# The last expert's up and down matrices in the slots of gate 14 and up 14, and its activation ahead of the first total's gate

**Profiler page.** How to read it: one execution, slowest core, us unless ns; L and a number is a source line. 1 busy time by engine, 2 the same in 40 slices (tenths; PEclk the granted TensorE clock), 3 DMA queues, 4 the chain that set the end, 5 groups by cost and what they waited for, 6 DMA issues and landing times. The chain is left out here.

```text
span 946.2 us, 19909 instructions
## 1 busy us (share of the span) xinstructions
PE 884.3 (93%) x8641; PEld 442.2 (47%) x8641; DVE 365.8 (39%) x977; ACT 216.5 (23%) x528; POOL 102.6 (11%) x137
## 2 busy tenths in 40 slices
PE   3999998899899999779999999999999999999984
PEld 3544444777656665533444443443444443433431
DVE  4255635888766766811112021121113120210126
ACT  3132223666645653400000000000000000000012
POOL 2021200000000000100110111011101101110225
PEclk9999999999999999899999999999999999999998
DMA  9997532300001116969999999999999999999983
GB/s 337 351 367 279 212 144 96 122 2 1 2 1 46 45 46 239 414 242 405 398 396 411 397 398 403 404 397 397 411 397 397 396 410 398 398 407 391 359 321 151
DMA packets 77717, 269.31 MB, mean 285 GB/s; under 512 B 6208, under 2 KB 9984, under 8 KB 77632
## 3 DMA queue, kind: packets, MB, share of 16 engines
q1 hardware_dynamic: 72384, 251.42, 67.8%
q0 software_dynamic: 4160, 13.90, 5.1%
q10 hardware_dynamic: 1088, 2.74, 0.7%
HBM read 252.06 MB, written 15.99 MB: 283 GB/s over the span
## 5 line engine op out<-in xcount | busy, mean ns | idle before, releaser
L954 PE MATMUL ps<-ring,reg 128*32 128x512 f32 x1792 | 201.6, 592 | 0.0
L1812 DVE TENSOR_SCALAR mod<-ps,kt 64x512 f32<-64x512 f32 x30 | 22.5, 750 | 255.9 <-PE ps L954 255.7
L954 PEld LDWEIGHTS ps<-ring,reg 128*32 128x32 f32 x1792 | 59.1, 110 | 111.8 <-issue 103.3
L966 PE MATMUL ps<-ring,values_in 128*32 128x256 f32 x1536 | 93.6, 386 | 4.0 <-issue 2.9
L1325 ACT ACTIVATE reg<-ps 128x256 f32<-128x256 f32 x16 | 6.1, 384 | 366.6 <-PE ps L1006 354.1
L954 PE MATMUL ps<-ring,kt 128*32 128x512 f32 x768 | 86.8, 592 | 0.0
L809 PE MATMUL ps<-ring,reg 128*128 128x512 f32 x160 | 76.4, 604 | 0.0
L966 PEld LDWEIGHTS ps<-ring,values_in 128*32 128x32 f32 x1536 | 50.0, 112 | 54.1 <-issue 24.8
L655 PE MATMUL ps<-ring,reg_qt 128*128 128x512 f32 x160 | 70.6, 594 | 0.0
L966 PE MATMUL ps<-ring,reg 128*32 128x256 f32 x1024 | 60.9, 379 | 2.5 <-DMA ring<-in_w_down 1.9
L1269 ACT ACTIVATE ring<-ps 128x640 f32<-128x640 f32 (+3 forms) x80 | 44.4, 555 | 72.5 <-PE ps L738 69.9
(11 more groups left out here) (235 smaller groups left out, 1000.7 us busy)
## 6 DMA issues: line engine op xcount, KB each, us to landing
ring<-in_w_up SPq DMA_DIRECT2D x32, 2048.0 KB, 22.7
ring<-in_w_down SPq DMA_DIRECT2D x32, 2048.0 KB, 22.8
ring<-in_w_gate SPq DMA_DIRECT2D x16, 2048.0 KB, 21.6
reg_qt<-in_w_gate SPq DMA_DIRECT2D x16, 2048.0 KB, 22.9
ring<-in_w_ada SPq DMA_DIRECT2D x12, 2048.0 KB, 12.2
reg<-in_x_sample SPq DMA_DIRECT2D x8, 512.0 KB, 6.5
ring<-in_w_in SPq DMA_DIRECT2D x2, 2048.0 KB, 14.1
ring<-in_w_out SPq DMA_DIRECT2D x2, 2048.0 KB, 10.0
```

The costliest lines, as they stand in the source:

```text
L954: last = pe.matmul(o[64 * n + r:64 * n + r + 32, :], x(4 * hf + j, r), w[:, j, n * HALF:(n + 1) * HALF], start=(hf == 0 and j == 0), stop= ...
L966: last = pe.matmul(o[32 * q:32 * q + 32, :], x(c), w[:, j, q * QUART:(q + 1) * QUART], start=(c == 0), stop=(c == KC - 1))
L1812: dve.tensor_scalar(put_l[:, n * HALF:(n + 1) * HALF], ps[rows, 3, :], g_l[rows, e:e + 1], None, ALU.mult)
```

**Starting point.**

| what | value |
|---|---|
| median of 3 runs | 948.37 us |
| the profiled execution's own time | 948.19 us |
| its span in the profile | 946.2 us |
| TensorE (PE) busy | 884.3 us (93%) |
| VectorE (DVE) / ScalarE (ACT) / GpSimd (POOL) busy | 365.8 / 216.5 / 102.6 us |
| bytes moved by DMA | 269.31 MB, mean 285 GB/s |
| DMA rate in most slices of the experts' part | 390 to 414 GB/s |

**Computes.**

```python
def expert_choice_moe(h, w_router, w_gate, w_up, w_down):
    ...
    xg = jax.vmap(lambda hb, ib: hb[ib])(h, idx)          # 64 latent and 16 context rows per expert
    a = jnp.einsum('becd,edf->becf', xg, w_gate)
    u = jnp.einsum('becd,edf->becf', xg, w_up)
    y = jnp.einsum('becf,efd->becd', jax.nn.silu(a) * u, w_down) * g[..., None].astype(h.dtype)
    return jax.vmap(lambda yb, ib: jnp.zeros((T, D), yb.dtype).at[ib.reshape(-1)].add(yb.reshape(-1, D)))(y, idx)

def ffn_sublayer(...):
    h = modulate(x, g_pre_ffn, shift, scale)
    return x + gate * rms_norm(expert_choice_moe(h, ...), g_post_ffn)
```

**Change tried.** The load order at the end becomes up 13, gate 15, down 13, up 14, up 15, down 14, down 15. Up 15 goes into slots 0 and 1, once TensorE has used gate 14; down 15 into slots 2 and 3, once it has used up 14. TensorE reads them there, in the same order of work as before. The buffers of the last stage (`gated`, `squares`) move to slots 4 and 5. VectorE does the last expert's activation ahead of the first total's gate, not behind it.

```diff
-        gated = ring[:, 0:TILES * D].rearrange("p (t d) -> p t d", t=TILES)
-        squares = [ring[:, (TILES + t) * D:(TILES + t + 1) * D] for t in range(3)] + \
-                  [ring[:, 2 * UNIT + t * D:2 * UNIT + (t + 1) * D] for t in range(2)]
+        downs = ring[:, 4 * UNIT:6 * UNIT]
+        gated = downs[:, 0:TILES * D].rearrange("p (t d) -> p t d", t=TILES)
+        squares = [downs[:, (TILES + t) * D:(TILES + t + 1) * D] for t in range(3)] + \
+                  [ring[:, t * D:(t + 1) * D] for t in range(2)]
...
-            for e in range(E - 3, E):
-                refill(e, 1)
-                if e + 2 < E:
-                    refill(e + 2, 0, odd=True)
-                refill(e, 2)
+            refill(E - 3, 1)
+            refill(E - 1, 0, odd=True)
+            refill(E - 3, 2)
+            refill(E - 2, 1)
+            for half in (0, 1):
+                sp.wait_ge((gate_a, gate_b)[half], E - 1)
+                expert_weight(E - 1, 1, half, half)
+            refill(E - 2, 2)
+            for half in (0, 1):
+                sp.wait_ge((up_a, up_b)[half], E - 1)
+                expert_weight(E - 1, 2, half, 2 + half)
...
                 final = e == E - 1
-                weight_in(2, e)
+                up, down = ((0, 1), (2, 3)) if final else ((2, 3), (4, 5))
+
+                def up_in(half):
+                    if final:
+                        gate_in(half, E // 2, 0)
+                    else:
+                        weight_in(up[half], e)
+
+                up_in(0)
                 pe.wait_ge(silu_done, e * 2 + 2)
-                product_c(2, GC[:, QUART:], context_of(e))
-                product_l(2, U, rows_of(e)).then_inc(up_a, 1)
...
+                product_c(up[0], GC[:, QUART:], context_of(e))
+                product_l(up[0], U, rows_of(e)).then_inc(up_a, 1)
...
-                weight_in(4, e)
+                weight_in(down[0], e)
                 pe.wait_ge(actT_c_ready, e + 1)
-                product_c(4, YC[:, 0:QUART], acts_c)
+                product_c(down[0], YC[:, 0:QUART], acts_c)
...
+            activations(E - 1)
             gate_sum(0)
-            activations(E - 1)
```

More of the change, by code:

```diff
@@ L993, in expert @@
                 final = e == E - 1
-                weight_in(2, e)
-                pe.wait_ge(silu_done, e * 2 + 2)
-                product_c(2, GC[:, QUART:], context_of(e))
-                product_l(2, U, rows_of(e)).then_inc(up_a, 1)
-                weight_in(3, e)
-                product_c(3, GC[:, QUART:], context_of(e)).then_inc(up_c, 1)
-                product_l(3, U, rows_of(e)).then_inc(up_b, 1)
+                up, down = ((0, 1), (2, 3)) if final else ((2, 3), (4, 5))
[5 more added lines that the diff above has]
+                up_in(0)
+                pe.wait_ge(silu_done, e * 2 + 2)
+                product_c(up[0], GC[:, QUART:], context_of(e))
+                product_l(up[0], U, rows_of(e)).then_inc(up_a, 1)
+                up_in(1)
+                product_c(up[1], GC[:, QUART:], context_of(e)).then_inc(up_c, 1)
+                product_l(up[1], U, rows_of(e)).then_inc(up_b, 1)
                 pe.wait_ge(act_c_ready, e + 1)
@@ L1020, in expert @@
                     product_c(SLOTS * ((e + 1) % 2) + 1, GC[:, 0:QUART], context_of(e + 1))
-                weight_in(4, e)
+                weight_in(down[0], e)
                 pe.wait_ge(actT_c_ready, e + 1)
-                product_c(4, YC[:, 0:QUART], acts_c)
+                product_c(down[0], YC[:, 0:QUART], acts_c)
                 if final:
-                    weight_in(5, e)
-                    product_c(5, YC[:, 0:QUART], acts_c).then_inc(down_c, 1)
+                    weight_in(down[1], e)
+                    product_c(down[1], YC[:, 0:QUART], acts_c).then_inc(down_c, 1)
                     pe.wait_ge(actT_l_ready, e + 1)
-                    product_l(4, Y, acts_l).then_inc(down_a, 1)
-                    product_l(5, Y, acts_l).then_inc(down_b, 1)
+                    product_l(down[0], Y, acts_l).then_inc(down_a, 1)
+                    product_l(down[1], Y, acts_l).then_inc(down_b, 1)
                     return
                 pe.wait_ge(actT_l_ready, e + 1)
[L1032 to L1035, removed]
+                product_l(down[0], Y, acts_l).then_inc(down_a, 1)
+                weight_in(down[1], e)
+                product_c(down[1], YC[:, 0:QUART], acts_c)
+                product_l(down[1], Y, acts_l).then_inc(down_b, 1)
                 if e == E - 2:
```

**Estimate beforehand.** It took one weight queue streaming without pause, with in-order TensorE only just behind, as the bound where the change acts. Sum: 948.4 + 4.9 (stand) - 1.3 (activation first) = 952.0 us; range 947.5 to 955.0 in 8 cases of 10.

**Effect.** The kernel now needs 0.65% more time.

The changed kernel took 955.22 us (median of 6 runs, 952.94 to 958.0) against 948.7 us before (6 runs): a ratio of 1.0065, 95% interval 1.0046 to 1.0085, so slower by about 6.2 us. The profiled execution has a span of 953.9 us, 7.7 us more than before. TensorE's lines have moved: the latent product is now L961 (it was L954) and the context product L973 (it was L966).

A forecast was written before the change was run, and what follows sets the result against it.

The forecast's parts named there:

- The places in the queue: Weight queue at the end: up 15 takes down 14's places; down 14's first half lands near 898.2, TensorE stands 4.9 us.
- TensorE has nothing else to do ahead of it: TensorE before down 14's first half: no other work to fill the wait, so it stands 898.2 - 893.3 = 4.9 us.
- The strongest way to no slowdown: Weight queue: up 15 ten microseconds sooner moves halves closer, down 14 lands by 893.3; only the gain remains, 947.1 us.
- those 4.9 us: Behind TensorE's stand: down 14's end, expert 14's scatter, the totals and all of expert 15 go back 4.9 us.
- The 1.3 us given back: Behind up 15: with the activation first, about 1.3 of TensorE's 1.87 us of waits, ahead of ScalarE's second square, come back.
- The quicker scatter: Expert 14's scatter: may be quicker with the weights already in, but then waits for TensorE's part; given no time.

**Why the time came out above the prediction's 952.0 us.**

**The main cause.** The change lets the last expert's up matrix (up 15) go ahead of expert 14's down matrix (down 14) in the one queue that streams the weights in halves of 2 MB. Down 14's first half then lands at 898.5 us of the span instead of 886.7. TensorE works in order, has to wait for it and stands for 4.88 us. Its granted clock falls to half meanwhile, which costs another 1.7 to 2.5 us in the two profiles that have the full stand. The kernel took 955.22 us against 948.7 (ratio 1.0065). With the old order of the loads and all the rest of the change kept it took 950.0 against 948.52 (1.0013, interval 0.9999 to 1.0027); with the loads' part of the change alone it took 955.06 (1.0074).

**The places in the queue: right.** The prediction said that up 15 takes down 14's two places, that down 14 lands near 898.2, and that TensorE stands for 4.9 us. It landed at 898.5 and TensorE stood for 4.88. With down 14 moved by one place only, the time was 949.76 (1.0010), since its first half had had 6.6 us to spare and one place is about 5.8. "TensorE has nothing else to do ahead of it" holds only for the fixed order of the program: the latent rows of gate 15's second half, whose weights TensorE had already used at 891.76, stood behind down 14 and took 3.61 us (911.39). No run moved them into the wait, so whether they can go there and what they would give back is open.

**The strongest way to no slowdown: it did not happen.** The prediction allowed that the queue, given up 15 sooner, would pack the halves closer. The queue did move more in 875 to 885 (403 GB/s after, 360 before), yet down 14 still landed where the count of places put it.

**The clock: a term that was missing.** "Down 14's end, expert 14's scatter, the totals and the whole of expert 15 go back by those 4.9 us" leaves out what the stand does to the products behind it. The granted clock was 0.50 in the windows from 897 to 903, and the two products on the first half took 3.64 and 4.42 us, where they take 1.9 and 3.6 at full clock. Up 15 was begun 7.55 us later against up 14, not 4.9. With 20 products of the identity put into the wait, so that TensorE did not stand, the clock stayed at 1.00 and 2.47 us of this came back in the profile (15.05 against 17.52 from the first product on down 14 to the first on up 15); the timed median was 953.65 us (1.0054), lower by 1.6 us, but that difference alone is within the two intervals. The Trainium skill, "TensorE: Matmul & The Clock Gate", section "HAM oscillation — how this bites in real kernels", describes the same thing: a wait for a DMA drops the clock, so that the next piece of work begins slowly. With that this case's trace agrees: the clock was 0.50 behind a stand of 4.88 us and again 0.50 (window 899 to 901) behind the one of 4.58 us in the kernel with the loads' part alone.

**The 1.3 us given back: a term that came to nothing.** The prediction took them off because, with the activation first, ScalarE's second square, which leads the chain of totals, would come sooner behind up 15. It did, by 1.08 us, but the distance from there to the end grew by 1.00 us. Most of that is one step. GpSimd does two small steps per total, and those steps pace the chain; the second total's last one takes 1.40 us in the changed kernel where it took 0.57, and VectorE's gate of the third total now runs beside it. The activation's move alone, on the kernel before, measured a ratio of 1.0000 (0.9989 to 1.0011); there the first total's steps are stretched as well, from 0.24 and 0.58 us to 0.89 and 1.40. The prediction followed the chain to the square and took the rest for rigid. The Trainium skill, "GPSIMD Engine Reference", section "8. Key points", says that GpSimd shares its SBUF interfaces with VectorE and contends with VectorE instructions that have two SBUF inputs. This case's traces agree: the steps of 1.40 us stood beside gates, which read two operands from SBUF, and the steps of 0.24, 0.57 and 0.58 us stood mostly beside the activation, one of whose inputs is in PSUM, or beside an idle VectorE. No run changed an operand's place alone, so the cause of the stretch is supported and not shown.

**The quicker scatter: a term put at nothing.** "The scatter may be quicker with the weights already in, but it then waits for TensorE's part" gave it no time. With the loads' part of the change alone, the time from the issue of this scatter to the first square fell from 10.57 to 8.97 us, and the whole stretch from up 15 to the end took 36.63 us instead of 37.88. So these profiles show about the size that was predicted for the give-back, but with the quicker scatter and not with the activation, and with the activation moved as well it is gone again (37.80 us). That is one profiled execution of each; the timed runs, 955.06 and 955.22 us, do not tell the two kernels apart.

**The sum.** Predicted 4.9 - 1.3 = 3.6 us; in the profiles 5.05 + 2.50 - 1.08 + 1.00 = 7.47 us; in the timed runs about 6.2 us. The median of 955.22 us lies 0.2 us above the stated range, which ended at 955.0; the ratio 1.0065 on the 948.37 us from which the prediction started gives 954.5, just inside it. The slowdown is over 0.5%, which had been given a chance of 0.28, against 0.66 for staying within 0.5%.

**What stays open.** How much the half clock costs in a typical execution is not known well: the two profiles have 2.50 and 1.71 us, and the ratios 1.0065 and 1.0054 give 1.0 us, with intervals that also allow none. Why the kernel with the old load order is 1.2 us above before, if it is at all, was not pursued; its profile shows the same longer end (25.49 us) as the activation alone.

**What to carry to other kernels.**

Before a load is moved ahead in a queue, take the landing and the first use of the load that it overtakes. The difference is the slack, here 6.6 us, and it held one place of about 5.8 us but not two. Where TensorE comes to stand for a time like the 4.6 to 4.9 us here, add the products behind it at half clock to the price (1.7 to 2.5 us here). A gain ahead of a chain that another engine paces has to be followed to the last instruction: moving one operation on VectorE changed what ran beside GpSimd's steps and took the gain back.

**What the runs showed of the hardware.**

Issuing loads earlier did not end the stream sooner. After the change, the second half of the last expert's down matrix was issued at 886.2 and landed at 913.6; before it was issued at 903.9 and landed at 913.5. With only two issued halves still under way the rate was half. A window of the kernel before, when both halves of up 15 had been issued and, until 898.71, nothing behind them:

```profile
897.00:899.00 2.00, 2.00 (x28) 0.75 (x24) 0.00 (x0) 0.00 (x0) 0.00 (x0) 1.00 0.51 211
```

The changed kernel has the same from 905 on, with 209 GB/s from 905 to 907. Bytes were outstanding, but the mean busy share of the 16 DMA engines was 0.51 in both. It looks as if a part of them had run ahead and was out of work, and the slower ones set the landing. No run tested this.

Filling products of the identity with itself cost 0.23 us each: 40 of them are 80 instructions in the trace and took 9.20 us. The transposes of the same shape are one instruction each (L1011, four in 0.60 us), and their pace had led me to expect half of it.
